# Gate columns of blocks 1 to 3 moved from the opening into the second projection pass of a hybrid mixer and PEER layer

### Which function is being tuned?

```python
proj = x @ w_in          # q_gla k_gla v_gla g_gla a_gla q_sb k_sb v_sb
o_gla = rms_norm(gla_mixer(q_g, k_g, v_g, log_a)) * silu(g_g)      # gated by the columns that are moved
o_sb = rms_norm(stick_breaking(q_s, k_s, v_s))
x = layer_norm(ALPHA * x + concat([o_gla, o_sb]) @ w_out)
# PEER: per token 8 heads x 16 experts out of 16384
qry = x @ w_query; scores = qry . sub_keys; top 16 of each half, best 16 of 256 sums -> idx, gate
h = gelu(sum_d(expert_u[idx] * x))                  # one dot product per token and slot
x = layer_norm(ALPHA * x + sum_k(gate * h * expert_v[idx]))
```

### What does the change do?

The gate tiles of blocks 1 to 3 leave the opening. "gg" becomes the first group of the second pass, with its own two weight pieces loaded again, three 128x512 outputs and a Silu on the way out; the steps that waited for three groups wait for four. The turns of the linear group and the sweep for block 1 start at tick 26 instead of 20. VectorE adds every odd row of block 0 below slot 52 instead of 44. The first gathers into slots 4 to 7 wait for earlier tiles.

```diff
-PASS_2 = ["qs", "ks", "vs"]
+PASS_2 = ["gg", "qs", "ks", "vs"]
-SHARED = 44
+SHARED = 52
@@ TILES
-         [("vg", "x", b) for b in range(1, NB)] + [("gg", "x", b) for b in range(1, NB)])
+         [("vg", "x", b) for b in range(1, NB)])
-PASS_2_AT, LINEAR_AT, TURN_AT, STICK_1_AT = 1, 1, 20, 20
+PASS_2_AT, LINEAR_AT, TURN_AT, STICK_1_AT = 1, 1, 26, 26
@@ gpsimd
-            free = {0: TILE_AT["vs", 0], 2: TILE_AT["vg", NB - 1], 4: TILE_AT["gg", NB - 1], 6: TILE_AT["gg", NB - 1]}
+            free = {0: TILE_AT["vs", 0], 2: TILE_AT["vg", NB - 1], 4: TILE_AT["gg", 0], 6: TILE_AT["vg", NB - 1]}
@@ project_rest
-                for j in range(3 if g == "vs" else 4):
+                for j in range(3 if g in ("gg", "vs") else 4):
-                    if g == "vs":
+                    if g in ("gg", "vs"):
                         mm = t.matmul(bk[:], xT_rest[k][:, j * P:(j + 1) * P], w, start=k == 0, stop=k == KC - 1)
@@ z
-                    pe.wait_ge(p2_copied, 3)
+                    pe.wait_ge(p2_copied, len(PASS_2))
@@ evacuate_rest
+                    if g == "gg":
+                        ins = a.activation(gg[:, j + 1, :], bk[:], ACT.Silu)
+                    elif g == "vs":
@@ softplus_log, copy_oT
-                    act.wait_ge(p2_done, KC * 3)
+                    act.wait_ge(p2_done, KC * len(PASS_2))
@@ gate
-                    dve.wait_ge(ev_done, TILE_AT["gg", b] + 1)
+                    if b:
+                        dve.wait_ge(p2_copied, PASS_2.index("gg") + 1)
+                    else:
+                        dve.wait_ge(ev_done, TILE_AT["gg", 0] + 1)
```

### Where does the old version spend its time?

The page is one execution under the profiler, slowest core; times in us unless marked ns, Lnnn a source line. Parts: engine busy times, 40 slices in busy tenths (PEclk is TensorE's granted clock), DMA queues, the critical chain, the costliest instruction groups (busy, mean ns, idle before and its releaser), DMA issues.

```text
span 1620.7 us, 12649 instructions
## 1 busy us (share of the span) xinstructions
PE 1339.7 (83%) x3680; PEld 649.8 (40%) x3680; DVE 1090.3 (67%) x2437; ACT 662.2 (41%) x1693; POOL 610.6 (38%) x529
## 2 busy tenths in 40 slices
PE   8999999688867799879777798898677787888775
PEld 3445554344333345434333344443333333333332
DVE  0223788767877777767767777677778766677754
ACT  0341333764333466533333386633333433333322
POOL 0000433334445344443444344443344443444441
PEclk9999999989988999999889999999898999999999
DMA  8454899999999999999999999999999999999994
GB/s 277 177 172 181 345 412 386 375 353 416 410 411 416 415 420 420 421 415 412 407 415 401 407 407 382 390 415 413 407 416 416 411 416 417 417 422 418 421 418 205
DMA packets 127253, 618.02 MB, mean 381 GB/s; under 512 B 11840, under 2 KB 45648, under 8 KB 61520
## 3 DMA queue, kind: packets, MB, share of 16 engines
q0 software_dynamic: 73728, 536.90, 80.7%
q1 hardware_dynamic: 53456, 80.31, 14.1%
HBM read 615.08 MB, written 2.10 MB: 381 GB/s over the span
## 4 chain that ended last, share of the span: by engine, by line
PE 43%; DMA 38%; ACT 8%; DVE 6%; issue 3%; POOL 1%; SPq 0%; DVEq 0%; POOLq 0%; ACTq 0%
DMA ring<-in_experts_dram,idx 36%; PE bank L809 23%; PE bank L585 4%; PE bank L778 4%; DVE ring L1270 3%; PE bank L616 3%; PE bank L582 2%; PE bank L752 2%; DMA wst<-in_w_query_dram 2%; ACT small L1034 2%; POOL ring L560 1%; ACT L1030 1%; ACT diag L1040 1%; PE bank L690 1%; ACT L925 1%
## 5 line engine op out<-in xcount | busy, mean ns | idle before, releaser
L809 PE MATMUL bank<-ring,diag 128*128 128x512 f32 x1740 | 871.4, 646 | 255.7 <-ACT diag L1040 244.5
L560 POOL DMA_INDIRECT ring<-in_experts_dram,idx x512 | 607.7, 1187 | 979.9 <-PE bank L809 689.5
L809 PEld LDWEIGHTS bank<-ring,diag 128*128 128x128 f32 x1740 | 339.5, 204 | 706.3 <-ACT diag L1040 347.2
L1270 DVE CUSTOM_DVE_ANT_0 ring<-ring,linear_sb 128x1024 f32<-128x1024 f32 x256 | 311.5, 1222 | 202.9 <-DMA ring<-in_experts_dram,idx 202.2
L1270 DVE CUSTOM_DVE_ANT_0 ring<-ring,x_first 128x1024 f32<-128x1024 f32 x256 | 309.2, 1222 | 128.5 <-DMA ring<-in_experts_dram,idx 127.6
L1030 ACT ACTIVATE small<-small 128x2 f32<-128x2 f32 x256 | 51.9, 203 | 604.2 <-DVE small L1270 603.3
L1040 ACT ACTIVATE diag<-ident,small 128x128 f32<-128x128 f32 x435 | 155.1, 395 | 8.4
L1034 ACT ACTIVATE small<-small 128x1 f32<-128x1 f32 x512 | 122.8, 287 | 8.4
L778 PE MATMUL bank<-wst,x1T 128*128 128x256 f32 x512 | 117.8, 384 | 2.9 <-DMA wst<-in_w_query_dram 2.9
L778 PEld LDWEIGHTS bank<-wst,x1T 128*128 128x128 f32 x512 | 98.2, 192 | 29.1 <-issue 16.8
L1283 DVE SCALAR_TENSOR_TENSOR acc<-ring,small,acc 128x1024 f32<-128x1024 f32 x77 | 98.4, 1278 | 15.3 <-ACT small L1034 12.4
(11 more groups left out here) (170 smaller groups left out, 1019.5 us busy)
## 6 DMA issues: line engine op xcount, KB each, us to landing
wst<-in_w_query_dram SPq DMA_DIRECT2D x32, 1024.0 KB, 25.3
wst<-in_w_out_dram SPq DMA_DIRECT2D x16, 1024.0 KB, 11.2
ring<-in_w_in_dram SPq DMA_DIRECT2D x4, 2048.0 KB, 10.4
ring<-in_experts_dram,idx POOLq DMA_INDIRECT x512, 12.7
wst<-in_w_in_dram SPq DMA_DIRECT2D x6, 1024.0 KB, 13.1
ring<-in_xT_dram SPq DMA_DIRECT2D x4, 512.0 KB, 7.0
wst<-in_w_in_dram SPq DMA_DIRECT2D x4, 512.0 KB, 7.7
wst<-in_w_in_dram SPq DMA_DIRECT2D x1, 2048.0 KB, 9.3
```

Of the source, the lines that this page charges most:

```text
L560: g.indirect_dma_start(rows[s], None, experts, bass.IndirectOffsetOnAxis(ap=idx[:, col:col + 1], axis=0)).then_inc(landed[s], 16)
L809: mm = t.matmul(bank[n][:], diag[:, s, :], rows[s][:, D + n * 512:D + (n + 1) * 512], start=VALS[m] == (VALS[b * SLOTS - 1] if b else 0) + ...
L1270: ins = v.tensor_tensor_reduce(u, u, x_sb[b % 2], 1.0, 0.0, ALU.mult, ALU.add, dots[:, s:s + 1])
```

### How fast was the old version?

| | us |
|---|---|
| median of three runs | 1620.71 (1619.13 to 1624.13) |
| profiled execution | 1622.63, span 1620.7 |
| busy: PE, DVE, ACT, POOL | 1339.7, 1090.3, 662.2, 610.6 |
| gathers, 512 | 536.90 MB of 618.02 MB |

### What was predicted before the run?

The prediction took transfers to set the pace of block 0, with TensorE close behind. Head start -13, extra weights +5 and sweep crowding +2 summed to -6 us, 1614.5 us, range 1605 to 1625.

### What happened to the run time?

New time over old: 0.9932, so faster.

The changed kernel takes 1610.13 us (1608.17 to 1611.30) against 1620.71 us (1616.56 to 1624.13), medians of five runs each: 10.6 us less, ratio 0.9932 with a 95% interval of 0.9915 to 0.9948, which is 8 to 14 us.

What follows compares the result with a forecast made beforehand.

Steps and rivals of the forecast that it cites:

- The head start: Before 180 us: 14 us of transfer time go unused; with slots 4 to 7 free early, about 13 us are recovered.
- The transfers set the pace of block 0, TensorE is close behind.: Block 0 from 180 us: DMA full at 411 GB/s sets the pace; the ring lets TensorE lag or lead four ticks.
- TensorE's moved work: Opening to first ticks: 20.6 us of passes move; TensorE starts 13 us earlier with 17 us more, staying about where it was.
- The later, crowded sweep: Sweep for block 1, in ticks 26 to 43 instead of 20 to 43: its crowding charged at 2 us more.
- The sharing: Block 0: two more rows given to VectorE take 2 x 1.72 = 3.4 us away from TensorE.
- The extra weights: Saturated stretch: two more 1 MB weight pieces, 2.1 MB, cost 5 us at 411 GB/s.
- The feared side: Group's ticks: TensorE paces, the crowded sweep starves the ring, some 8 us of sweep stalls, 1631 us; chance of slower 0.16.

### Why the direction was right, and which terms were wrong

**The main cause.** The change takes 20.6 us of TensorE passes out of the stretch before the first expert row can be used, and at the same time frees four ring slots that had been held until 166 us; TensorE's first weighted sum of expert rows comes at 156.8 instead of 171.1 us. Both halves are needed. With 17.2 us of TensorE passes put back into the opening (matmuls whose result nobody uses), and the gathers left early, the kernel takes 1623.7 us. With the fifth gather held to 167 us, and TensorE left early, it takes 1624.9 us. The changed kernel takes 1610.1 us and the one before 1620.7: either loses the whole gain. Both of these kernels still carry the moved passes and weights, so they end at or a little above the kernel before.

**The head start** was forecast at 13 us, as transfer time that comes back once all eight gathers go out early. The size held: the unused share from 140 to 180 us fell from 14.2 to 2.4 us, so 11.8 us, and the first sum moved by 14.3 us. The reason held only in part. In the kernel before nobody waited for a row of the gathers issued up to 180 us, so the unused transfer time cost nothing there as long as TensorE was busy with the opening; with TensorE early and the rows late, VectorE waits 11.77 us for them.

**"The transfers set the pace of block 0, TensorE is close behind."** This step failed up to about 247 us. It was read from a DMA share of 1.02 at 411 GB/s. With all eight gathers as early as in the changed kernel and only TensorE's passes back in the opening, 13.6 us were lost. The trace before had it in other rows, for the gathers issued from 180 to 260 us:

```profile
  DVE ring L1270: 0.7, 2
...
DMA to landing us min/median/max: 7.2/9.5/11.5
```

VectorE waited for a landing only twice, 0.7 us in all, and a row was there 9.5 us (median) after its issue. The chain that ended last ran over TensorE from 171 to 247 us, with no transfer in it; after that comes a piece of the query weights:

```profile
171.06 1.96 PE bank L809 x4
...
244.55 2.59 PE bank L616 x8
247.16 26.56 DMA wst<-in_w_query_dram
```

TensorE waited 2.9 us for that piece; in the changed kernel it waits for none there. Gathers paced the kernel only later: for those issued from 380 to 420 us the median to landing was 14.5 us before and 15.6 us after. The two demands happened to be nearly equal up to 247 us, so the share could not tell which one led.

**TensorE's moved work** was said to use up the head start and leave TensorE about where it was, 13 us earlier with 17 us more to do. This step failed: the 53rd gather goes at 303.0 instead of 319.1 us, still 16.1 us earlier. From the 37th to the 53rd gather, the ticks in which the second pass now goes on, the changed kernel needs 54.9 us, the one before 57.9 us, and the one before with only the sweep moved to tick 26 needs 50.6 us. The work fills TensorE time that had been idle (it was busy 15.8 and 15.4 of 20 us from 280 to 320 us, and is busy 19.5 and 18.8 now), so by these traces it costs 54.9 - 50.6 = 4.3 us there, the transfers of its weights included. These are single traces: two kernels of nearly the same time that differ in VectorE's share alone lie about 3 us apart over the same gathers (61.2 and 57.9 us).

**The later, crowded sweep** was charged with +2 us. This step failed in its sign: in the kernel before, with nothing else changed, it takes 4.8 us off (1616.9 against 1621.6 us; 1.5 to 6.2 us by the interval). With that term the forecast's sum would have been -13 + 5 - 5 = -13 us, and -10.6 us (8 to 14) was measured. In the changed kernel the sweep was not moved back alone. The forecast's own terms give 1614.7 us, not 1614.5. That it came out on the right side, and the time within its range, is partly luck: it put the pace on the wrong side and this term at the wrong sign.

**The sharing** (VectorE takes the odd rows below slot 52 instead of 44) was credited with 3.4 us less of TensorE. In the kernel before it changes nothing that shows (1621.3 against 1620.8 us, ratio 0.9999); with VectorE's share in the changed kernel put back to the odd rows below slot 44, the time is 1611.8 against 1610.1 us with overlapping intervals, which leave room for up to about 6 us. Whether it matters with the moved columns stays open.

**The extra weights**, 2.1 MB or 5 us, were not tried alone. One pair of runs bears on them and the moved work together: with the passes put back into the opening the changed kernel takes 1623.7 us, 6.9 us more than the kernel before with only the later sweep (1616.9 us), though its first sum is not later (167.35 against 169.41 us). So the moved passes and their weights cost some 7 us (uncertain by about 3) when TensorE starts late. The measured gain is 14 + 4.8 - 10.6 = 8 us short of the two gains, which fits; how it splits between weights and passes stays open.

**Why each undoing costs more than the 10 us or so by which it moves the third sum** (from 170.5 to 181.2 and 180.8 us). With the fifth gather held, the fourth sum is already 12.8 us later, because the passes behind TensorE's wait run at the lower clock, and the 37th gather goes 12.8 us later. With the passes put back, the 37th gather goes 10.7 us later than in the changed kernel and the 53rd 16.7 us, a wait of 3.2 us for a piece of the query weights among them; that trace is of the slowest of the ten runs (1626.6 us), and the rest stays open.

**The feared side**, 1631 us by a starved ring and sweep stalls, did not come: the DMA share stays at 1.02 from 300 to 420 us.

### What carries over to other kernels?

Work that only fills gaps before a long stream can still hold the stream up, by the engine's time and by the buffers it reads. Here both had to go: with either alone the kernel was no faster than before (1623.7 and 1624.9 us, against 1610.1 with both gone and 1620.7 before). A full DMA share does not show that transfers set the pace: look whether anyone waits for a landing, and whether the chain that ended last holds a transfer. Where a chain of many short waits stands among the ticks is worth a trial: six ticks later took 4.8 us off here, where 2 us more had been expected.

### What did the runs show of the hardware?

The emptied opening slows TensorE. From 140 to 160 us it is busy 15.05 instead of 20.00 us, and its granted clock falls from 1.00 to 0.83. In the timeline of PE after:

```profile
144.30 0.65 PE L644 MATMUL bank<-linear_sb,diag 64*64 64x128 f32 x8
148.53 1.12 PE L644 MATMUL bank<-linear_sb,diag 64*64 64x128 f32 x8 [3.58 <-DVE linear_sb L1131]
150.44 1.12 PE L644 MATMUL bank<-linear_sb,diag 64*64 64x128 f32 x8 [0.79 <-DVE linear_sb L1131]
151.48 5.45 PE L778 MATMUL bank<-wst,x1T 128*128 128x256 f32 x16
156.77 1.88 PE L809 MATMUL bank<-ring,diag 128*128 128x512 f32 x4
```

After a wait of 3.58 us eight passes take 1.12 instead of 0.65 us, and a query of sixteen takes 5.45 us where it takes 3.72 with the opening filled: part of it runs at the lower level, 1.2 instead of 2.4 GHz. Together these three groups take 2.7 us more (0.47 + 0.47 + 1.73), and TensorE waits 4.8 us for VectorE in this stretch; these 7.5 us are about what lies between the 20.6 us taken out and the 14.3 us by which the first sum comes earlier. With the fifth gather held, four passes after 8.69 us of idleness and some short ones took 3.62 instead of 1.88 us. The Trainium skill says in TensorE: Matmul & The Clock Gate, Part 1: "the default state is throttled, and activity releases the throttle"; these rows agree.

At a share of 1.02 or 1.03 the DMA engines moved 404 to 422 GB/s in the stretches of 20 us of the changed kernel from 160 to 600 us. The Trainium skill puts the ceiling of the SBUF ports at 435 GB/s, and a core's part of the HBM at about 358 (DMA: Bandwidth & Descriptors, Where 436 GB/s comes from); the first agrees, and the second did not bind here, with one core at work.
